# Two small matmuls turned round in a hybrid decoder layer: the router's logits and the attention's values

### Which function is being tuned?

```python
def layer(x):                              # x: 1 x 4096 x 1024, float32
    z = rmsnorm(x, norm_mix_g) @ w_in      # 1024 -> 2312
    aq, ak, av, su, cq, ck, cv, ci, cf, co, gu, gv = split(z)
    y_a = sliding_window_sink_attention(aq, ak, av, sinks)   # 4 query heads, 2 key/value heads of 64, window 128
    y_b = s5_mixer(su); y_c = mlstm_mixer(cq, ck, cv, ci, cf, co); y_d = sgu_mixer(gu, gv)
    x = x + concat(y_a, y_b, y_c, y_d) @ w_out
    h = rmsnorm(x, norm_ffn_g)
    g_logits = h @ wg + bg                 # 4 groups: the best one is taken
    e_logits = h @ we + be                 # 4 x 8 experts: the best two of that group
    x = x + sum of the two experts' (silu(h @ w_gate) * (h @ w_up)) @ w_down, weighted
    return rmsnorm(x, norm_final_g)
```

### Which lines change?

In the attention's product the values become the stationary factor and the probabilities stream: four calls with 256 columns each write `o` transposed, for two key/value heads into the upper and lower 64 partitions of bank 4. ScalarE copies it into the tile of `qT`, two transposes bring it back, and VectorE multiplies by 1/denominator in the next tile's head and not in its own tile's tail. In the router the weights become stationary (72 columns: the high and low parts of 36 weights side by side) and the transposed rows stream in high and low parts, all in the rounded format; a matmul with two stacked identities adds the two halves of the 72 result rows and turns them back. ScalarE and VectorE now split both halves of the transposed rows, where each copied one, and ScalarE copies the 72 rows.

```diff
--- before.py
+++ after.py
@@ -257,9 +257,10 @@
         lrs = sb("lrs", [P, 1])
         vn = sb("vn", [P, GW])
         mix = sb("mix", [P, 3 * GW])
+        oT = qT
 
         b = [ctx.enter_context(nc.psum_tensor(f"a_bank{n}", [P, 512], F32)) for n in range(8)]
-        uses = [4, 3, 3, 3, 4, 1, 1, 3]
+        uses = [4, 3, 3, 3, 5, 1, 1, 3]
         bank = [Bank(sem(f"a_full{n}"), sem(f"a_free{n}"), uses[n]) for n in range(8)]
 
         weights_in = sem("weights_in")
...
@@ -564,6 +565,9 @@
                 if projecting:
                     act.wait_ge(su_out, t * 16 + 32)
                     evac_z(tp, 4)
+                bank[4].wait_full(act, t, 3)
+                nc.scalar.activation(oT[:], b[4][:, 0:GW].rearrange("p (c n) -> p c n", c=2), ACT.Copy)\
+                    .then_inc(bank[4].free, 1)
 
             def prologue():
                 square(0)
...
@@ -604,11 +608,13 @@
                     nc.vector.tensor_tensor(xT_lo[:, 4 * k:4 * k + 4, :], b[k][:].rearrange("p (k n) -> p k n", k=4),
                                             xT_hi[:, 4 * k:4 * k + 4, :], ALU.subtract).then_inc(bank[k].free, 1)
 
-            def head(t, j, i, projecting, norming):
+            def head(t, j, i, projecting, norming, previous=True):
                 chain.tile(t)
                 zt = z
                 if projecting:
                     evac_xT(t + 1, [0])
+                if previous:
+                    mix_attention(t - 1)
                 dve.wait_ge(z_ready, (t + 1) * len(ZCHUNKS))
                 nc.vector.tensor_tensor(gates[:], zt[:, GATES:GATES + 8], gate_b[:], ALU.add).then_inc(gates_ready, 1)
                 if projecting:
@@ -784,14 +790,17 @@
 
                 dve.wait_ge(hrs_ready, t + 1)
                 chain.done(gated)
-                mixed = chain.post(nc.vector.tensor_tensor(mx[:, GW:2 * GW].rearrange("p (h d) -> p h d", h=HEADS),
-                                                           hc[:], bc(hrs[:], DH), ALU.mult))
-                bank[4].wait_full(dve, t, 3)
-                nc.vector.tensor_tensor(mx[:, 0:GW].rearrange("p (h d) -> p h d", h=HEADS),
-                                        b[4][:, 0:GW].rearrange("p (h d) -> p h d", h=HEADS), bc(rden[:], DH),
-                                        ALU.mult).then_inc(bank[4].free, 1)
+                nc.vector.tensor_tensor(mx[:, GW:2 * GW].rearrange("p (h d) -> p h d", h=HEADS), hc[:], bc(hrs[:], DH),
+                                        ALU.mult).then_inc(hc_mixed, 1)
+
+            def mix_attention(t):
+                bank[4].wait_full(dve, t, 4)
+                nc.vector.tensor_tensor(mix[:, 0:GW].rearrange("p (e c d) -> p c e d", e=2, c=2),
+                                        b[4][:, 0:GW].rearrange("p (c e d) -> p c e d", c=2, e=2),
+                                        rden[:].rearrange("p (e c) -> p c e", c=2).unsqueeze(3)
+                                        .to_broadcast([P, 2, 2, DH]), ALU.mult).then_inc(bank[4].free, 1)
                 bank[4].wait_free(dve, t + 1, 0)
-                chain.done(mixed)
+                dve.wait_ge(hc_mixed, t + 1)
                 dve.sem_inc(mix_ready, 1)
 
             for n, (k, c, w) in enumerate(pieces):
...
@@ -823,6 +832,7 @@
                 tail(t, n)
                 head(t + 1, (t + 1) % 2, (t + 1) // 2, t + 1 < TILES - 1, t + 1 < TILES - 2)
             tail(TILES - 1, n)
+            mix_attention(TILES - 1)
 
         @block.tensor
         def _(pe):
@@ -952,13 +962,18 @@
                 pe.wait_ge(va_ready, t + 1)
                 bank[3].wait_free(pe, t + 1, 0)
                 bank[4].wait_free(pe, t, 3)
-                for h in range(HEADS):
-                    for s in range(2):
-                        ins = nc.tensor.matmul(b[4][:, 64 * h:64 * h + 64], pT[:, h, s, :],
-                                               va[:, s, 64 * (h // 2):64 * (h // 2) + 64], start=s == 0, stop=s == 1)
+                for s in range(2):
+                    for e in range(2):
+                        rows = slice(64 * e, 64 * e + 64)
+                        ins = nc.tensor.matmul(b[4][rows, 0:GW], va[:, s, rows], pT[:, 2 * e:2 * e + 2, s, :],
+                                               start=s == 0, stop=s == 1)
                 ins.then_inc(bank[4].full, 1)
                 if norming:
                     transpose_x(t + 2)
+                bank[4].wait_free(pe, t, 4)
+                for c in range(2):
+                    ins = nc.tensor.transpose(b[4][:, c * P:(c + 1) * P], oT[:, c, :], ident[:])
+                ins.then_inc(bank[4].full, 1)
 
             def prologue():
                 transpose_x(0)
@@ -1392,11 +1407,13 @@
         xn = [sb(f"m_xn{j}", [P, D]) for j in range(2)]
         sq = sb("m_sq", [P, D])
         ss, rs = sb("m_ss", [P, 1]), sb("m_rs", [P, 1])
-        xnT = sb("xnT", [P, KD, P])
+        xnT_hi, xnT_lo = sb("xnT_hi", [P, KD, P], F32R), sb("xnT_lo", [P, KD, P], F32R)
+        w_r_both, w_r_hi = sb("w_r_both", [P, KD, 2 * R], F32R), sb("w_r_hi", [P, KD, 2 * R], F32R)
+        logit_rows, fold = sb("logit_rows", [2 * R, P]), sb("fold_sb", [2 * R, R])
 
         b = [ctx.enter_context(nc.psum_tensor(f"m_bank{n}", [P, 512], F32)) for n in range(8)]
 
-        uses = [1, 1, 1, 1, 2, 1, 1, 1]
+        uses = [1, 1, 1, 1, 2, 2, 1, 1]
         bank = [Bank(sem(f"m_full{n}"), sem(f"m_free{n}"), uses[n]) for n in range(8)]
...
@@ -1527,9 +1546,15 @@
                                          ACT.Copy).then_inc(mT_hi_ready, 1)
 
             def evac_xnT(t):
-                bank[XNT].wait_full(act, t, 0)
-                nc.scalar.activation(xnT[:, 0:4, :], b[XNT][:].rearrange("p (k n) -> p k n", k=4), ACT.Copy)\
-                    .then_inc(bank[XNT].free, 1)
+                for k in range(2):
+                    bank[XNT + k].wait_full(act, t, 0)
+                    nc.scalar.activation(xnT_hi[:, 4 * k:4 * k + 4, :],
+                                         b[XNT + k][:].rearrange("p (k n) -> p k n", k=4), ACT.Copy)\
+                        .then_inc(xnT_hi_ready, 1)
+
+            def evac_rows(t):
+                bank[LOGIT].wait_full(act, t, 0)
+                nc.scalar.activation(logit_rows[:], b[LOGIT][0:2 * R, 0:P], ACT.Copy).then_inc(bank[LOGIT].free, 1)
 
             def slot(t, j, i):
                 if has(t - 2):
@@ -1544,6 +1569,8 @@
                 act.wait_ge(x2_ready, t + 3)
 
                 nc.scalar.activation(sq[:], x2[j][:], ACT.Square, scale=D ** -0.5, accum_out=ss[:]).then_inc(sq_ready, 1)
+                if has(t - 2):
+                    evac_rows(t - 2)
                 if has(t + 1):
                     evac_mT(t + 1)
 
@@ -1555,10 +1582,14 @@
                     if t == 0:
                         gate_tanh(0)
                         evac_mT(0)
+                nc.scalar.activation(w_r_both[:, :, 0:R], w_r[:], ACT.Copy).then_inc(w_r_rounded, 1)
+                nc.scalar.activation(w_r_hi[:, :, 0:R], w_r[:], ACT.Copy).then_inc(w_r_rounded, 1)
+                nc.scalar.activation(w_r_hi[:, :, R:2 * R], w_r[:], ACT.Copy, scale=0.0).then_inc(w_r_rounded, 1)
 
             def epilogue():
                 for t in range(TILES - 2, TILES):
                     evac_xnT(t)
+                    evac_rows(t)
...
@@ -1598,13 +1629,16 @@
                                     mT_hi[:, part, :], ALU.subtract).then_inc(bank[MIXT + k].free, 1)
 
             def evac_xnT(t):
-                bank[XNT + 1].wait_full(dve, t, 0)
-                V.tensor_copy(xnT[:, 4:8, :], b[XNT + 1][:].rearrange("p (k n) -> p k n", k=4))\
-                    .then_inc(bank[XNT + 1].free, 1)
+                for k in range(2):
+                    part = slice(4 * k, 4 * k + 4)
+                    bank[XNT + k].wait_full(dve, t, 0)
+                    dve.wait_ge(xnT_hi_ready, t * 2 + (k + 1))
+                    V.tensor_tensor(xnT_lo[:, part, :], b[XNT + k][:].rearrange("p (k n) -> p k n", k=4),
+                                    xnT_hi[:, part, :], ALU.subtract).then_inc(bank[XNT + k].free, 1)
 
             def logit(t):
-                bank[LOGIT].wait_full(dve, t, 0)
-                V.tensor_tensor(logits[:, bass.ds(t, 1), :].rearrange("p a r -> p (a r)"), b[LOGIT][:, 0:R], b_r[:],
+                bank[LOGIT].wait_full(dve, t, 1)
+                V.tensor_tensor(logits[:, bass.ds(t, 1), :].rearrange("p a r -> p (a r)"), b[LOGIT][:, P:P + R], b_r[:],
                                 ALU.add).then_inc(bank[LOGIT].free, 1)
 
             chain = Chain(dve, choice, 21)
@@ -1664,10 +1698,10 @@
                 for n in range(2):
                     bank[PROD + n].wait_free(dve, t + 1, 0)
                 dve.sem_inc(x2_ready, 1)
+                if has(t + 1):
+                    evac_mT(t + 1)
                 if has(t - 2):
                     logit(t - 2)
-                if has(t + 1):
-                    evac_mT(t + 1)
                 dve.wait_ge(xn_out[j], (i + 1) * 16)
```

(28 more changed lines are left out.)

### What does the profiler show before the change?

How to read it: one execution, slowest core, us unless ns; L and a number is a source line. 1 busy time by engine, 2 the same in 40 slices (tenths; PEclk the granted TensorE clock), 3 DMA queues, 4 the chain that set the end, 5 groups by cost and what they waited for, 6 DMA issues and landing times. The chain is left out here.

```text
span 3741.3 us, 65911 instructions
## 1 busy us (share of the span) xinstructions
PE 3568.3 (95%) x18643; PEld 2973.5 (79%) x18644; DVE 2248.9 (60%) x4791; ACT 1345.7 (36%) x3097; POOL 1427.2 (38%) x1159
## 2 busy tenths in 40 slices
PE   7999999999996889999967999999999999999997
PEld 5888888888885777888856878887888888888886
DVE  5666666666676865666678555553446476452773
ACT  5544545445443532222222322333232233323322
POOL 1222222222221100000006666665666677666553
PEclk9999999999997999999968999999999999999999
DMA  4110100101001113333327566664657577664664
GB/s 133 34 34 22 34 27 30 34 22 34 30 26 62 37 62 124 119 121 122 124 80 247 178 204 193 201 198 131 191 173 213 168 242 223 180 190 116 194 191 118
DMA packets 171426, 454.72 MB, mean 122 GB/s; under 512 B 18080, under 2 KB 26336, under 8 KB 171104
## 3 DMA queue, kind: packets, MB, share of 16 engines
q1 hardware_dynamic: 140976, 354.45, 28.3%
q0 software_dynamic: 30400, 99.68, 11.4%
HBM read 337.12 MB, written 117.47 MB: 122 GB/s over the span
## 5 line engine op out<-in xcount | busy, mean ns | idle before, releaser
L2149 DVE CAST w_hi<-w_raw 128x2048 fp32r<-128x2048 f32 x192 | 285.0, 1484 | 621.4 <-PE e_bank L2356 617.6
L2354 PE MATMUL e_bank<-w_hi,e_xT_hi 128*128 x1520 | 611.3, 402 | 19.8 <-issue 13.2
L2355 PE MATMUL e_bank<-w_lo,e_xT_hi 128*128 x1520 | 601.3, 396 | 0.0
L2356 PE MATMUL e_bank<-w_hi,e_xT_lo 128*128 x1520 | 601.1, 395 | 0.0
L2151 DVE TENSOR_TENSOR w_lo<-w_raw,w_hi 128x2048 fp32r<-128x2048 f32 x192 | 527.1, 2745 | 6.6
L848 PE MATMUL a_bank<-a_w_hi,a_xT_hi 128*128 128x512 f32 (+1 forms) x1280 | 494.0, 386 | 15.4 <-DVE a_xT_lo L604 11.1
L850 PE MATMUL a_bank<-a_w_hi,a_xT_lo 128*128 128x512 f32 (+1 forms) x1280 | 478.0, 373 | 0.0
L849 PE MATMUL a_bank<-a_w_lo,a_xT_hi 128*128 128x512 f32 (+1 forms) x1280 | 477.7, 373 | 0.0
L2354 PEld LDWEIGHTS e_bank<-w_hi,e_xT_hi 128*128 128x128 f32 x1520 | 287.7, 189 | 89.8 <-issue 26.7
L2213 POOL DMA_INDIRECT x_dram<-ys,icol x95 | 240.2, 2529 | 308.6 <-ACTq L2302 293.5
L2356 PEld LDWEIGHTS e_bank<-w_hi,e_xT_lo 128*128 128x128 f32 x1520 | 287.2, 189 | 67.5
(11 more groups left out here) (415 smaller groups left out, 6497.6 us busy)
## 6 DMA issues: line engine op xcount, KB each, us to landing
w_raw<-in_w_gate SPq DMA_DIRECT2D x64, 1024.0 KB, 5.6
w_raw<-in_w_up SPq DMA_DIRECT2D x64, 1024.0 KB, 5.4
w_raw<-in_w_down SPq DMA_DIRECT2D x64, 1024.0 KB, 6.9
a_x<-in_x SPq DMA_DIRECT2D x32, 512.0 KB, 3.7
m_x<-in_x SPq DMA_DIRECT2D x32, 512.0 KB, 4.8
x_dram<-m_x SPq DMA_DIRECT2D x32, 512.0 KB, 2.6
xn_dram<-m_xn SPq DMA_DIRECT2D x32, 512.0 KB, 3.0
w_raw<-x_dram SPq DMA_DIRECT2D x32, 512.0 KB, 5.3
```

The lines of the kernel that those rows point to most:

```text
L2149: V.tensor_copy(w_hi[:, part, :], raw[r][:]).then_inc(w_hi_ready, 1)
L2354: nc.tensor.matmul(out[:], lhs_hi[:, k, :], hi, start=k == 0, stop=False)
L2355: nc.tensor.matmul(out[:], lhs_hi[:, k, :], lo, start=False, stop=False)
L2356: return nc.tensor.matmul(out[:], lhs_lo[:, k, :], hi, start=False, stop=k == last)
```

### What were the times without the change?

| | before |
|---|---|
| median of three runs | 3750.72 us |
| the profiled execution's own time | 3743.06 us |
| its span | 3741.3 us |
| mean granted TensorE clock | 0.976 |
| TensorE busy | 3568.3 us (95%) |
| VectorE, ScalarE, GpSimd busy | 2248.9, 1345.7, 1427.2 us |
| TensorE busy in 400 to 800 us (projection stage) | 397.68 of 400 us |
| TensorE busy in 1500 to 1900 us (merging stage) | 398.19 of 400 us |

### What was expected?

The prediction took TensorE to bound both changed stages. From 3750.7 us it took off 21 for the attention and added 2 for the router and one-time costs: about 3732 us, range 3717 to 3749.

### What happened to the run time?

Run time stayed within half a per cent, up by 0.22%.

The changed kernel takes 3758.4 us (median of 12 runs, 3751.95 to 3765.56), the kernel before 3750.45 us (median of 12 runs, 3744.53 to 3755.64): 8 us more, a ratio of 1.0022 with a 95% interval of 1.0014 to 1.0029. 3732 us was forecast, with a range of 3717 to 3749.

What follows compares the result with a forecast made beforehand.

Steps and rivals of the forecast that it cites:

- The attention's product, in eight matmuls: TensorE, attention: eight matmuls into alternate output halves at 0.107 us each, about 0.95 us with changes of tile shape.
- two new transposes 0.22: TensorE, attention: two added transposes take 0.22 us; with the product's change, 0.5 to 0.6 us less a tile.
- Halves that don't overlap: Attention: no overlap at 256 columns; with narrow rounded matmuls above 0.106 us, 3770 us; chance of slower 0.08.
- The end of a tile becomes 0.65 us shorter: Attention on TensorE, up to the next projection: matmul savings and a removed wait together save 0.65 us a tile.
- 0.65 us x 32 = 21 us saved: Attention, all tiles: 0.65 us saved in each of 32, 21 us in all.
- TensorE's wait of 0.21 us for the low half of x: Before the projection: TensorE waited 0.21 us for VectorE's low half; the attention multiplication no longer stands ahead of that.
- ScalarE's new copy: End of the attention's tile: ScalarE's added copy hides under the transposes of x.
- The router's 16 matmuls: Router on TensorE: 72 stationary columns should take 0.06 to 0.1 us, against 0.106 before, plus 0.2 for the fold.
- What the router gives back becomes idle time: After the router: the next product waits for VectorE's mT_lo, so time saved becomes idle, minus 0.1 to plus 0.2 us a tile.
- minus 0.1 to plus 0.2 us a tile: Router: range given for its effect per tile, without saying which sign is a gain.
- 3 us paid once: Outside the tiles: weight rounding, the fold's load and a longer drain add some 3 us once.
- The router's half costs 2 us together: Router's tiles and the one-time costs together: plus 2 us on the kernel's time.

### Why was the prediction wrong?

The main cause of the measured 8 us more: the load of the next x became late. The change moves VectorE's multiplication of the attention by 1/denominator from the end of its tile to the head of the next. SyncE's program waits for that result before it issues the store of the mix, and the load of x comes after that store in the same program. So in the tile looked at the load went out 1.60 us after the projection's start and not 0.10, ScalarE stood 1.86 us before its square of x where it had stood 0.97, and what ScalarE does behind it begins the mLSTM chain on VectorE whose end, `qk`, TensorE needed at once. The chain started 1.17 us later, and a scan in it took 0.88 us where it had taken 0.48. TensorE's idle time at the product on `qk` rose from 2.1 to 33.7 us. With the load issued ahead of the store and the rest of the change left in, that idle time was 2.1 us again and the kernel took 3720.64 us, against 3758.4 as changed and 3748.46 before. With the load made late in the kernel before, and nothing else, the idle time was 31.7 us, the scan took 0.88 to 0.95 us, and the kernel took 3781.01 us. With the load issued first in the kernel before, and nothing else, it took 3749.93 us against 3749.48: no gain of its own.

Point by point:

- *The attention's product, in eight matmuls that write the two halves of the output partitions in turn, would take 0.95 us since the halves overlap, and two new transposes 0.22.* Right. The eight matmuls take 1.02 us to the next group (525.76 to 526.78), (1.08 - 0.40) / 7 = 0.097 us apart, and the transposes 0.21 (527.71 to 527.92). Halves that don't overlap were the strongest rival named, and didn't happen: matmuls with as many columns and full-width output are 0.21 us apart in the same trace. The Trainium skill ("TensorE: Matmul & The Clock Gate", Part 3) says that where a matmul fills only part of the array's 128 rows or columns, several can run in it concurrently. This trace agrees, with 0.097 us.
- *The end of a tile becomes 0.65 us shorter.* Right: 0.66 us in the tile looked at, and (1109.0 - 1091.3) / 31 = 0.57 us a tile as the mean of the projection stage when the load was issued first. Why the mean is 0.09 less is not shown.
- *That is 0.65 us x 32 = 21 us saved, with nothing else in the way.* This is the step that failed. The prediction followed what VectorE and ScalarE do at the end of the tile up to the next projection, and there it is right in both: TensorE's wait of 0.21 us for the low half of x is gone, and ScalarE's new copy makes no wait at the projection. It didn't ask who else waits for the moved result. `mix_ready` has other listeners than the multiplication's neighbours: SyncE, with the load of x behind it. Nor did it see how little slack lay beyond: in the kernel before `qk` was done at 537.52 and its product started at 537.77, so the chain could take 0.25 us of delay at most, and 1.57 us came (1.17 from the later start, 0.40 from the longer scan). The projection stage came out 16.1 us longer, not 21 shorter; with the load issued first it was 17.7 shorter.
- *The router's 16 matmuls, now in the rounded format with 72 stationary columns, will be 0.06 to 0.1 us apart.* Right, near the low end: they go from 1730.41 to 1731.45, 0.065 us apart, against 0.106 before. The Trainium skill ("TensorE: Matmul & The Clock Gate", LDWEIGHTS) puts a weight load at its number of columns over 1.2, in ns. By that an estimate for 128 columns is 107 ns and for 72 it is 60. The traces agree roughly: the matmuls start 106 and 65 ns apart.
- *What the router gives back becomes idle time ahead of the next product, minus 0.1 to plus 0.2 us a tile.* The mechanism is right; the size lies at the edge or outside. The forecast doesn't say which sign is the gain: read as a gain, its middle and the 3 us paid once give 3 - 0.05 x 32 = 1.4 us, near the 2 that the sum uses; read as a cost they give 4.6, which the sum doesn't fit. From the router's start to the next product it is 1734.80 - 1730.41 = 4.39 us, against 4.60 before (1710.65 to 1715.25). The router and fold take 0.5 us less and 0.2 of it stays. The rest is lost ahead of the product, which starts 1734.80 - 1733.35 = 1.45 us after the transposes in front of it, where it was 1715.25 - 1714.13 = 1.12. What sets it is VectorE's mT_lo, as was forecast: it ended 4.36 us after the router's start before (1715.01) and ends 4.16 after it now (1734.57). ScalarE's added copy didn't lengthen that chain. It fell into time in which ScalarE had stood idle before mT_hi: 9.3 us in all before, 1.9 after. The merging stage came out 7.2 us shorter, 0.23 us a tile, just above the upper end of 0.2.
- *The router's half costs 2 us together, 3 us once for rounding, the fold's load and a longer drain among them.* Wrong in sign: with the router's edits alone the kernel took 3744.16 us, 4 less than 3748.46. Its merging stage was 6.6 us shorter in the trace, which leaves some 2 us for the rest; the 3 us were not measured by themselves.

The timelines of TensorE and VectorE in the changed merging stage:

```profile
1731.45 1.06 PE L1752 MATMUL m_bank<-m_ident,m_mix 128*128 128x128 f32 x8
1732.34 1.03 PE L1743 MATMUL m_bank<-m_glu_w,gyT 128*128 128x256 f32 x4
1733.21 0.31 PE L1777 MATMUL m_bank<-fold_sb,logit_rows 72*128 72x36 f32 x2
1733.35 1.07 PE L1761 MATMUL m_bank<-m_ident,m_xn 128*128 128x128 f32 x8
1734.80 0.50 PE L1787 MATMUL m_bank<-w_out_hi,mT_hi 128*128 128x512 f32 x1 [0.38 <-DVE mT_lo L1628]
```

```profile
1733.28 1.29 DVE L1628 TENSOR_TENSOR mT_lo<-m_bank,mT_hi 128x512 fp32r<-128x512 f32 x2 [1.97 <-ACT mT_hi L1545]
```

Not settled: the whole change was measured at +8 us, the attention's half alone at +17 and the router's at -4. The traces have +16.1 for the projection and -7.2 for the merging stage, which is 8.9, and the medians of the kernel before differ by 2 us between sets of runs (3748.46 to 3750.45). Nor is it shown why the scan takes longer when the load is late; what the traces show of it stands below.

### What carries over to other kernels?

When a result is made later in a schedule, list every engine that waits for its semaphore, SyncE's queue too, and then everything that stands behind that wait in each engine's fixed order: here a load that had nothing to do with the result. Put loads ahead of stores that wait for late results. And look at how long before its use the last link of each parallel chain is done (here 0.25 us): a list that shows no idle time at a product, or 2.1 us that all belong to the last tile, says nothing of the slack. And a gain in one place of the loop is worth nothing if the move that makes it takes more than that from a chain in another.

### What did the runs show of the hardware?

- TensorE's granted clock was at 0.50 (1.2 GHz) for a while in the state-space stage of the changed kernel's trace, a stage that is the same in both, where the trace before had 0.88 and then 1.00 (2.4 GHz) at about the same point of the stage. In time windows (time; busy us of TensorE, its weight loads, VectorE, ScalarE, GpSimd; clock; DMA share; GB/s), after:

```profile
1249.00:1261.00 12.00, 11.60 (x47) 10.88 (x48) 5.94 (x19) 8.09 (x24) 0.61 (x1) 0.50 0.01 1
1261.00:1273.00 12.00, 12.00 (x50) 10.71 (x51) 9.85 (x23) 5.04 (x15) 2.47 (x3) 0.81 0.15 44
```

  and before:

```profile
1236.00:1248.00 12.00, 11.68 (x69) 10.45 (x68) 9.19 (x27) 7.39 (x22) 3.08 (x4) 0.88 0.13 29
1248.00:1260.00 12.00, 12.00 (x68) 11.23 (x67) 11.94 (x28) 10.66 (x34) 0.00 (x0) 1.00 0.12 30
```

  TensorE did 47 matmuls in 11.60 us busy where it did 69 in 11.68. In the 12 us ahead of these windows it had been busy 6.76 us in the trace after and 7.46 us in the one before, at a mean granted clock of 0.78 in both. What decides between the two wasn't tested. This stage differs by 11.6 us between the two traces, more than the change's own effect, so the stages have to be compared and not the spans.
- Matmuls that write the two halves of the output partitions in turn overlap also with 128 input partitions and 256 streamed float32 columns: 0.097 us apart. The gate's product in the merging stage streams as many columns with full-width output, and its four are (1.03 - 0.40) / 3 = 0.21 us apart.
- VectorE's scan (128x128, in the mLSTM chain) takes 0.48 us or up to 0.95, and which it is goes with where it falls in GpSimd's scaling of x (2.85 us). In the traces before and after and in those of the five other kernels it never ends earlier than 1.39 us after that scaling started: started 0.51 us behind it, it takes 0.88; 0.44 behind, 0.95; 0.84 behind, 0.55; and from 0.92 us behind on, 0.48. A late x moves the scaling close ahead of the scan, and that is 0.40 us of the chain's delay in a tile, 27.0 us of scans in all against 15.7. Why that is so was not tested.
